# State-space chunks of a decoder layer: phase factors in two buffers, a new spread of the side steps, another order of the memory panels

**Profiler page.** One profiled execution on the slowest core, in us unless ns is written; L12 is line 12 of the kernel. 1 busy time (PEld: TensorE's weight loads), 2 busy tenths in 40 slices (PEclk: granted clock), 3 DMA queues, 4 the chain that ended last, 5 costly groups with the idle time before them and its releaser, 6 DMA issues.

```text
span 2548.6 us, 38150 instructions; the slowest of 8 cores (2522.9 to 2548.6 us)
## 1 busy us (share of the span) xinstructions
PE 2236.6 (88%) x14408; PEld 1239.2 (49%) x14408; DVE 848.9 (33%) x1398; ACT 549.0 (22%) x978; POOL 443.8 (17%) x368
## 2 busy tenths in 40 slices
PE   4796578877777776989999999999999999999998
PEld 2354344444444444555655445644654465446543
DVE  4552754544464143333222342111111111111133
ACT  5551231112121173333111122100110011001111
POOL 5674522444440000100000000000000000000000
PEclk9897788889898888999999999999999999999999
DMA  9647222322224843974834443323432344234431
GB/s 248 199 144 158 44 60 57 81 61 49 61 65 108 170 80 54 158 128 82 216 67 84 83 83 67 67 50 67 83 69 50 69 87 71 50 72 81 70 112 83
DMA packets 55873, 235.03 MB, mean 92 GB/s; under 512 B 8320, under 2 KB 22912, under 8 KB 33536
## 3 DMA queue, kind: packets, MB, share of 16 engines
q0 software_dynamic: 23616, 153.66, 34.2%
q1 hardware_dynamic: 30928, 72.65, 8.8%
q10 hardware_dynamic: 1152, 6.29, 0.6%
HBM read 359.68 MB, written 27.59 MB: 152 GB/s over the span
## 4 chain that ended last, share of the span: by engine, by line
PE 73%; DVE 12%; DMA 7%; issue 3%; ACT 3%; SPq 1%; POOL 1%; DVEq 0%; ACTq 0%; POOLq 0%
PE ps L743 68%; DVE arena L1384 7%; DMA arena<-tab_d 2%; DVE arena L1396 2%; DMA arena<-p_wo 2%; ACT arena L1096 1%; PE ps L802 1%; SPq L398 1%; PE ps L827 1%; DMA arena<-p_w 1%; DVE arena L1540 1%; POOL arena L568 1%; ACT L1096 1%; DVE ps L1384 1%; DMA arena<-p_v 1%
## 5 line engine op out<-in xcount | busy, mean ns | idle before, releaser
L743 PE MATMUL ps<-arena 128*128 128x432 bf16 (+4 forms) x11376 | 2061.3, 343 | 100.1 <-DVE arena L1384 36.1
L743 PEld LDWEIGHTS ps<-arena 128*128 128x128 bf16 x11376 | 1109.1, 99 | 1028.0 <-issue 170.9
L1384 DVE TENSOR_TENSOR arena<-arena,ps 128x512 f32<-128x512 f32 (+4 forms) x364 | 220.4, 606 | 879.3 <-PE ps L743 776.2
L1384 DVE TENSOR_TENSOR arena<-arena 128x432 bf16<-128x432 bf16 (+12 forms) x522 | 273.4, 524 | 504.1 <-ACT arena L1096 459.8
L568 POOL TENSOR_TENSOR arena<-arena 128x1152 f32<-128x1152 f32 (+4 forms) x136 | 267.0, 1963 | 247.9 <-PE ps L802 149.1
L1096 ACT ACTIVATE arena<-ps 128x432 bf16<-128x432 f32 (+3 forms) x216 | 104.3, 492 | 786.1 <-PE ps L743 786.1
L1096 ACT ACTIVATE arena<-ps,arena 128x432 f32<-128x432 f32 (+4 forms) x240 | 131.5, 560 | 570.3 <-PE ps L743 523.4
L557 POOL DMA_DIRECT2D arena<-p_w x64 | 33.8, 529 | 985.7 <-PE ps L743 857.1
L1096 ACT ACTIVATE arena<-arena 128x1 f32<-128x1 f32 (+8 forms) x150 | 124.6, 856 | 208.8 <-DVE arena L1384 157.6
L1396 DVE SCALAR_TENSOR_TENSOR arena<-arena 128x2048 bf16<-128x2048 f32 (+2 forms) x45 | 103.9, 2309 | 6.5 <-PE ps L743 1.6
L1099 ACT COPY arena<-ps 128x1024 bf16<-128x1024 bf16 (+7 forms) x132 | 72.7, 584 | 146.8 <-PE ps L743 111.1
(11 more groups left out here) (78 smaller groups left out, 513.6 us busy)
## 6 DMA issues: line engine op xcount, KB each, us to landing
arena<-p_w POOLq DMA_DIRECT2D x64, 1024.0 KB, 8.2
arena<-p_gate POOLq DMA_DIRECT2D x24, 1024.0 KB, 9.8
arena<-xm SPq DMA_DIRECT2D x18, 1024.0 KB, 13.9
y<-arena SPq DMA_DIRECT2D x9, 1024.0 KB, 3.9
arena<-xp SPq DMA_DIRECT2D x8, 1024.0 KB, 9.1
arena<-ck POOLq DMA_DIRECT2D x16, 512.0 KB, 13.2
arena<-cv POOLq DMA_DIRECT2D x16, 512.0 KB, 17.6
arena<-p_wo POOLq DMA_DIRECT2D x8, 1024.0 KB, 21.2
```

Source lines behind the costliest of these rows:

```text
L743: inst = E.matmul(bank(b)[:, 0:n], lhs(kc), rhs(kc), start=kc == 0, stop=kc == KC - 1)
L1384: E.tensor_tensor(out, a, b, op).then_inc(s_dve, did('dve', *name))
```

**Timings so far.**

| | us |
|---|---|
| median of the executions | 2547.06 |
| the profiled execution: its own time | 2550.11 |
| its span, core 2, the slowest of 8 (2522.9 to 2548.6) | 2548.6 |
| TensorE matmul busy | 2236.6 (88%) |
| VectorE busy | 848.9 (33%) |
| ScalarE busy | 549.0 (22%) |
| GpSimd busy | 443.8 (17%) |

**Reference program.**

```python
def s5_mixer(u, h_re, h_im, A_re, A_im, log_dt, B_re, B_im, C_re, C_im, D_skip, glu_w, glu_b, ssm_proj):
    ...                                              # ZOH: abr, abi, bbr, bbi
    bu_r = jnp.einsum('blgp,gnp->blgn', ug, bbr)
    bu_i = jnp.einsum('blgp,gnp->blgn', ug, bbi)
    bu_r = bu_r.at[:, 0].add(abr * hr0 - abi * hi0)
    bu_i = bu_i.at[:, 0].add(abr * hi0 + abi * hr0)
    ...
    _, _, hr, hi = lax.associative_scan(_ssm_combine, (a_r, a_i, bu_r, bu_i), axis=1)
    y = (jnp.einsum('blgn,gpn->blgp', hr, C_re) - jnp.einsum('blgn,gpn->blgp', hi, C_im)).reshape(bsz, L, S)
    y = y + D_skip * uf
    zg = jax.nn.gelu(y)
    zg = zg * jax.nn.sigmoid(zg @ glu_w + glu_b)
    return zg @ ssm_proj, hr[:, -1], hi[:, -1]

def decoder_layer(...):
    xn = rmsnorm(x, norm1_g)
    z = xn @ w_in                                    # u_pool | u_ssm | q | three gates
    y_pool, pool_new = pool_mixer(u_pool, ...)
    y_ssm, hr, hi = s5_mixer(u_ssm, ...)
    y_xa = memory_cross_attn(q, mem_k, mem_v, xa_wo) # mem_k, mem_v of the prompt: rmsnorm(mem) @ xa_wk, @ xa_wv
    merged = gates[:, :, 0] * y_pool + gates[:, :, 1] * y_ssm + gates[:, :, 2] * y_xa
    x = x + merged @ w_out
    return x + jnp.square(jax.nn.relu(rmsnorm(x, norm2_g) @ mlp_w1)) @ mlp_w2, ...
```

**Modification.**

1. `Tb` is split. The phase factors lie in two buffers `Rb[ch % 2]`, loaded for the next chunk in step 3 (once `Hprev` of the chunk before is done); the decays `rhot` keep one buffer, loaded in step 9 once the second scans are done (`scan`).
2. The sequence states lose their place in the resident memory: `h1a` is stored to scratch `h1_d` and comes back by chunk into `hso[ch % 2]`, with the initial states in `h0s[ch % 2]` (in f32; the bf16 copy `h0b` goes).
3. Side steps: 16 beside the pool projection as before, then 54 in the 48 units of the merge (every eighth unit takes two; TensorE does the second between the unit's two matmul groups), and 18 in the 24 units of `q` (three in each four).
4. Keys and values of the memory come a unit sooner (`K_AT`, `V_AT`: before, the last block was formed after `values(1)`, now ahead of it), the slots of the panels change order, and GpSimd issues one of them sooner. One value buffer of the sample attention, `Vs[1]`, moves to the room behind `zg`.

```diff
     zg_d = nc.dram_tensor('zg_d', [8, 128, NT], BF16, kind="Internal").ap()
+    h1_d = nc.dram_tensor('h1_d', [8, 128, 128], F32, kind="Internal").ap()
     mn_d = nc.dram_tensor('mn_d', [128, 4096], BF16, kind="Internal").ap()
...
         dg = alloc('S', [2, 128], BF16)
-        h1a = alloc('S', [8, 2, 4, 16])
-        h0b = alloc('S', [8, 2, 4, 16], BF16)
+        hso, h0s = [[alloc('S', [2, 4, 16]) for _ in range(2)] for _ in range(2)]
         s_a = top('S')
-        Tb = alloc('S', [3, 4, 128])
-        Rr, Ri, rhot = Tb[:, 0], Tb[:, 1], Tb[:, 2]
+        Rb = [alloc('S', [2, 4, 128]) for _ in range(2)]
+        rhot = alloc('S', [4, 128])
         St, Ht = alloc('S', [2, 4, 128]), alloc('S', [2, 4, 128])
...
         htb = alloc('S', [8, 4, 16])
+        h1a = alloc('S', [8, 2, 4, 16])
...
         back('S', s_c)
-        Vs = [alloc('S', [2, 1024], BF16) for _ in range(2)] + [KT.rearrange("p a b -> p (a b)").rearrange("p (a b) -> p a b", a=2)]
+        Vs = [alloc('S', [2, 1024], BF16), None] + [KT.rearrange("p a b -> p (a b)").rearrange("p (a b) -> p a b", a=2)]
         assert top('S') <= s_a
...
         zg = alloc('S', [8, NT], BF16)
+        Vs[1] = alloc('S', [2, 1024], BF16)
         assert top('S') <= s_b
...
         gated_panels('pool', 0, 'p_pp', R4)
-        for nm, slot in (('q0', 'R0'), ('q1', 'R1'), ('q2', 'R2'), ('k0', 'R3'), ('k1', 'R0'), ('q3', 'R1'), ('v1', 'R3'), ('v0', 'R2'),
-                         ('k2', 'R0'), ('v2', 'R2'), ('v3', 'R3'), ('k3', 'R1')):
+        for nm, slot in (('q0', 'R0'), ('q1', 'R1'), ('q2', 'R2'), ('k0', 'R3'), ('k1', 'R0'), ('v0', 'R1'), ('v1', 'R3'), ('q3', 'R0'),
+                         ('k2', 'R2'), ('k3', 'R1'), ('v2', 'R3'), ('v3', 'R2')):
             put((nm[0], int(nm[1])), 'p_' + nm[0], int(nm[1]), (slot,))
         for j in range(2):
-            put(('glu', j), 'p_glu', j, (('R0', 'R2')[j],))
-        R4 = ('R3', 'R1', 'R0', 'R2')
+            put(('glu', j), 'p_glu', j, (('R0', 'R1')[j],))
+        R4 = ('R3', 'R2', 'R0', 'R1')
         gated_panels('ssm', 1, 'p_sp', R4)
...
                 beside_pool[(i, g)] = len(beside_pool)
-        SM, SQ = 16, 64
-        K_AT = {4: (0,), 5: (1,), 7: (2, 3)}
-        V_AT = {6: 0, 7: 1}
+        beside_merge, beside_q = {}, {}
+        for p in range(48):
+            k = 16 + p + p // 8
+            beside_merge[divmod(p, 3)] = (k, k + 1) if p % 8 == 7 else (k,)
+        for t in range(24):
+            beside_q[divmod(t, 3)] = (70 + t // 4 * 3 + t % 4,) if t % 4 < 3 else ()
+        K_AT = {3: (0,), 4: (1,), 6: (2,), 7: (3,)}
+        V_AT = {5: 0, 7: 1}
...
 
-            def load_tab(ch):
+            def load_turns(ch):
                 E.wait_ge(sem('o_tab%d' % (ch % 2)), at('o_tab%d' % (ch % 2), ch))
-                load('tab', Tb.rearrange("p a b c -> p (a b c)"), tab_d[ch], ch)
+                load('turn%d' % (ch % 2), Rb[ch % 2].rearrange("p a b c -> p (a b c)"), tab_d[ch, :, 0:1024], ch)
+
+            def load_rho(ch):
+                load('rho', rhot.rearrange("p a b -> p (a b)"), tab_d[ch, :, 1024:1536], ch)
+
+            def load_h(ch):
+                load('h1_%d' % (ch % 2), hso[ch % 2].rearrange("p r g s -> p (r g s)"), h1_d[ch], ch)
+                load('h0_%d' % (ch % 2), h0s[ch % 2].rearrange("p r g s -> p (r g s)"), I['h0'][ch], ch)
...
                     if i == 4 and mc == 1:
+                        E.wait_ge(s_dve, at('dve', 'h1'))
+                        E.dma_start(out=h1_d.rearrange("c p n -> p c n"), in_=h1a.rearrange("p c r g s -> p c (r g s)")).then_inc(sem('o_h1'), did('o_h1', by=16))
                         E.wait_ge(s_act, at('act', 'read', 'T', 18, 0))
...
                     load('upre', upre, upre_d[ch + 1], ch + 1)
+                if ch < 7 and j == 3:
+                    if ch > 0:
+                        E.wait_ge(s_dve, at('dve', 'Hprev', ch - 1))
+                        E.wait_ge(sem('o_hs'), at('o_hs', ch - 1))
+                    load_turns(ch + 1)
+                    load_h(ch + 1)
                 if ch < 7 and j == 9:
-                    E.wait_ge(s_dve, at('dve', 'Hprev', ch))
-                    load_tab(ch + 1)
+                    E.wait_ge(s_dve, at('dve', 'scan', ch))
+                    load_rho(ch + 1)
                 if ch == 8 and j == 1:
...
                     E.wait_ge(s_dve, at('dve', 'hs', ch))
-                    E.dma_start(out=O['hs'][ch], in_=h1a[:, ch].rearrange("p r g s -> p (r g s)")).then_inc(sem('o_hs'), did('o_hs', ch, by=16))
+                    E.dma_start(out=O['hs'][ch], in_=hso[ch % 2].rearrange("p r g s -> p (r g s)")).then_inc(sem('o_hs'), did('o_hs', ch, by=16))
             for mc in range(8):
...
             E.wait_ge(s_pe, at('pe', 'u', 4, 7))
-            load_tab(0)
+            load_turns(0)
+            load_rho(0)
+            E.wait_ge(sem('o_h1'), 16)
+            load_h(0)
             load('upre', upre, upre_d[0], 0)
...
                         sem('o_p%d' % (i % 2)), did('o_p%d' % (i % 2), 'st', i, by=16))
-            for k in range(SM, SQ):
-                side(k)
+            for mc in range(16):
+                for g in range(3):
+                    for k in beside_merge[(mc, g)]:
+                        side(k)
             for mc in range(8):
                 for g in range(3):
-                    side(SQ + mc * 3 + g)
-                if mc == 3:
+                    for k in beside_q[(mc, g)]:
+                        side(k)
+                if mc == 2:
                     E.wait_ge(s_pe, at('pe', 'K', 7, 1))
...
                 for g in range(3):
-                    side(SM + mc * 3 + g)
+                    for k in beside_merge[(mc, g)]:
+                        side(k)
             for mc in range(8):
-                puts((2, 0, 1, 0, 1, 1, 2, 2)[mc])
+                puts((2, 0, 1, 0, 2, 1, 2, 1)[mc])
                 for g in range(3):
-                    side(SQ + mc * 3 + g)
+                    for k in beside_q[(mc, g)]:
+                        side(k)
...
                         group(banks, ('gate', nm, mc, gi), n, 16, lambda kc: gw[:, kc, (mc % 2) * 128:(mc % 2 + 1) * 128], lambda kc: xnT[:, kc, t0:t0 + n])
+                        if nm == 'pool' and len(beside_merge[(mc, gi)]) > 1:
+                            side(beside_merge[(mc, gi)][1])
                         if gi == 0:
...
                     C.name('pe', 'panel', bp)
-            gated_merge('pool', mixed, D4, lambda mc, gi: side(SM + mc * 3 + gi))
+            gated_merge('pool', mixed, D4, lambda mc, gi: side(beside_merge[(mc, gi)][0]))
 
...
                 for gi, (t0, n) in enumerate(TG):
-                    side(SQ + mc * 3 + gi)
+                    for k in beside_q[(mc, gi)]:
+                        side(k)
                     group(D4, ('q', mc, gi), n, 16, lambda kc: wt[:, kc, (mc % 2) * 128:(mc % 2 + 1) * 128], lambda kc: xnT[:, kc, t0:t0 + n])
...
                     values(V_AT[mc])
-                if mc == 7:
-                    keys(3)
...
                     gate('pool', mc, gi, bgate[:, mc:mc + 1])
-                    side(SM + mc * 3 + gi)
+                    for k in beside_merge[(mc, gi)]:
+                        side(k)
             def copy_k(j):
...
                     cp(qT[:, mc, t0:t0 + n], bank(bk('q', mc, gi))[:, 0:n], 'read', 'q', mc, gi)
-                    side(SQ + mc * 3 + gi)
+                    for k in beside_q[(mc, gi)]:
+                        side(k)
                 if mc in K_AT:
...
                         cp(Vb[:, mt, half * 512:(half + 1) * 512], bank(bk('V', half, mt)), 'read', 'V', half, mt)
-                if mc == 7:
-                    copy_k(3)
...
                 cmul(h1a[:, :, 0], h1a[:, :, 1], p8[0], p8[1], hall[:, :, 0], hall[:, :, 1], hta, htb)
-                cp(h0b, hall, 'h1')
+                C.name('dve', 'h1')
                 E.wait_ge(sem('c_cols'), 16 * 6)
...
                 if which == 'Xp':
-                    E.wait_ge(sem('tab'), at('tab', ch))
-                cmul(St[:, 0], St[:, 1], X(0, 0, 128), X(1, 0, 128), Rr, Ri, X(2, 0, 128), tq[1])
+                    E.wait_ge(sem('turn%d' % (ch % 2)), at('turn%d' % (ch % 2), ch))
+                R = Rb[ch % 2]
+                cmul(St[:, 0], St[:, 1], X(0, 0, 128), X(1, 0, 128), R[:, 0], R[:, 1], X(2, 0, 128), tq[1])
                 for p in range(4):
...
                 if j == 2:
+                    E.wait_ge(sem('rho'), at('rho', ch))
                     scans()
...
                     E.wait_ge(s_pe, at('pe', 'Xm', ch))
-                    tt(h1a[:, ch, 0], h1a[:, ch, 0], X(0, 128, 16), ALU.add)
-                    tt(h1a[:, ch, 1], h1a[:, ch, 1], X(1, 128, 16), ALU.add, 'hs', ch)
+                    h = hso[ch % 2]
+                    E.wait_ge(sem('h1_%d' % (ch % 2)), at('h1_%d' % (ch % 2), ch))
+                    tt(h[:, 0], h[:, 0], X(0, 128, 16), ALU.add)
+                    tt(h[:, 1], h[:, 1], X(1, 128, 16), ALU.add, 'hs', ch)
```

(18 more changed lines are left out.)

**Estimate beforehand.** With no engine full, a loop at each chunk's end (VectorE's Hprev, SyncE's table load, VectorE's turn, then y) was taken as the bound; 45 + 15 + 4 - 7 = 57 us saved gave 2490 us, range 2466 to 2518 us.

**Outcome.** Faster: a run takes 0.69% less time than it did.

| | before | after | ratio, 95% interval |
|---|---|---|---|
| median of the executions | 2547.86 us | 2529.35 us | 0.9931 [0.9907, 0.9955] |
| span of the profiled execution, slowest core | 2548.6 us | 2530.4 us | |

The account below looks back on a forecast made before the run.

Parts of the forecast that it names:

- 45 us saved on waits at the chunks' ends: At each chunk's end, two buffers take the table load out of the loop: about 45 us of TensorE's 61.0 us saved.
- 15 us by TensorE's clock: At y after long waits, three matmuls take 0.88 us against 0.53 us without a wait: about 15 us more saved.
- some 4 us by the panels: In the q stage, sooner panels take part of the 6.46 us wait for p_v: 4 us in the sum.
- 7 us given back by the denser merge: Six more side steps in the merge, shorter cover for VectorE and the values' last store uncovered: some 7 us back.
- shorter cover for VectorE: In the merge, doubled steps shorten the cover for VectorE in places: part of the some 7 us given back.
- the load would leave the loop: At each chunk's end, factors land half a chunk sooner and the turn follows Hprev at once: about 45 us saved.
- some 3 us in each of six or seven places: Gain from TensorE's clock at y where long waits go, given as about 15 us together.
- The way in which the prediction saw the kernel end slower: Denser merge makes VectorE's chain the limit, scratch loads queue, q stage waits for panels: about 2560 us, chance 0.04 slower.
- The scratch loads: Added loads queue behind weight panels, so each chunk loses the buffers' gain again; part of the about 2560 us case.

**Why the prediction was wrong.**

The prediction had the time at 2490 us (2466 to 2518): 45 us saved on waits at the chunks' ends, 15 us by TensorE's clock, some 4 us by the panels, and 7 us given back by the denser merge, 57 us in all. The measured time is 2529.35 us, against 2547.86 us before; by the ratio of 0.9931 it is 17.6 us less. The direction was right and the size was not. Two terms carry the 39 us that are missing, in about equal parts: six more side steps beside the merge took back some 25 us and not 7, and the buffers and the clock together gave 39 us and not 60.

**The main cause.** The change is two changes of opposite sign. Two buffers for the phase factors, with all else as before, take the kernel to 2506.75 us, 39 us faster than before. Spreading the side steps as 54 beside the merge and 18 beside `q`, put on top of that with the old panels, gives some 25 us back (2531.78 us; 2529.35 us with the new panels as well). Without the buffers the same spread, with the new panels, made the kernel 14 us slower than before (2559.16 us).

**The step that failed: what six more steps in the merge cost.** The prediction took 7 us for them, the doubled units and the last store together, without a sum. Call "merge" the time from the first gate of the pool's gated merge to the first copy of `q`, and "q stage" the time from there to the first scores of the attention, both as means of the 8 cores. From the kernel with the buffers alone to the one with the spread put on top, with the old panels in both, the merge went from 311.2 to 346.9 us, 35.7 us for six steps, and the q stage from 139.9 to 129.6 us, 10.3 us back: some 25 us net, as in the time of the whole. A step beside the merge is paid at nearly its chunk's rate: a chunk of ten steps, counted from one output `y` to the next, takes 65.8 us in the changed kernel, so six steps would be 6 x 6.58 = 39 us. Beside `q` the same six were worth 10 us. The rate is not exact: the same six steps cost 37.0 us with the new panels, 27.8 us without the buffers, and 29.2 us with the doubled units put elsewhere.

**Why at that rate.** The chunk took 65.9 us with ten units of the merge in it (the buffers alone), and 65.8 us with nine (the changed kernel). The units mostly fill time that VectorE's chain leaves: with ten, TensorE was busy 55.0 us and idle 9.8 us for each chunk of the merge (4.8 of them), with nine, busy 51.3 us and idle 13.2 us (5.4 of them): most of what a unit leaves free comes back as waiting. The chain of waits of the changed kernel, core 2 (start us, us, what; the short pieces left out), shows what TensorE waits for, from the turn of `Xm` to `y`:

```profile
587.86 0.71 DVE ps L1415
...
595.54 1.24 DVE arena L1572
596.87 2.91 DVE arena L1572
...
600.59 2.16 DVE arena L1415
...
606.29 0.71 DVE arena L1415
...
608.49 0.71 DVE ps L1415
609.30 0.70 DVE arena L1415
610.09 0.70 DVE arena L1415
610.89 0.71 DVE ps L1415
611.69 0.70 DVE arena L1415
612.49 0.70 DVE arena L1415
613.33 0.88 PE ps L857 x3
```

For 25.5 us (587.86 to 613.33) every piece of the chain, the short ones too, is VectorE's or its issue. Its six operations of a turn follow each other every 0.80 us. With four of the six left out of both turns of a chunk (8 x 0.80 = 6.4 us) the chunk fell from 65.8 to 61.3 us and the merge from 348.2 to 327.7 us, so VectorE's chain sets the pace, and most of what is cut from it comes off the chunk. The Trainium skill, page "VectorE: DVE Perf Modes", section on the TRN2 errata, gives (N+151)/0.96 ns for an fp32 `tensor_tensor` addition, 691 ns at 512 elements. The trace's 0.70 us for these operations, which also read PSUM, is close to it, but the chain pays 0.80 us for each.

**It is the count of steps, not only where the doubled ones lie.** The prediction named shorter cover for VectorE as the price of the doubled units. With five of the six pairs put on steps 5 and 6 of a chunk, off that chain, TensorE's waits for VectorE ahead of `y` fell from 29.7 to 14.4 us (means of the cores), but those ahead of `Xp` and `Xm` rose from 13.8 to 22.5 us and the chunk took 65.3 us. The merge was 7.8 us shorter but still 29.2 us longer than with the buffers alone, and the whole kernel took 2525.62 us, which its interval does not tell from the changed kernel's. So the shorter cover is worth about the 7 us that the prediction gave for everything; what it left out is the price of the six steps as such. Other places for the pairs were not tried, nor fewer than six of them.

**The buffers: mechanism right, two sizes off.** The prediction said that the load would leave the loop and the turn follow `Hprev` at once; the trace shows 0.8 us between them, where VectorE idled 10.24 us for the load before. The 45 us were worked out from the slowest core, where TensorE's waits for VectorE ahead of `y` came to 61.0 us. With the buffers alone these waits fell to 18.2 us on that kernel's slowest core, 42.8 us less and close to the 45, but over the 8 cores the mean fell from 54.2 to 19.0 us, 35 us. The clock's 15 us were too much; "some 3 us in each of six or seven places" is not that sum either, but 18 to 21 us. The granted clock did rise, from 0.87 to 0.92 over the cores before to 0.93 to 0.94 with the buffers alone (380 to 690 us). But TensorE's busy time in merge and q stage together, for the same matmuls, fell only from 388.5 to 382.1 us, some 6 us, while its idle time fell from 102.3 to 69.1 us (means of the cores). So buffers and clock were 60 us by the prediction and 39 us by the run.

**Panels.** The 4 us expected of them are not shown: with the old order the changed kernel took 2531.78 us against 2529.35 us, and the intervals of the two ratios overlap for the most part. They are not excluded either: on cores 0 to 3, whose clock was not lowered in either profiled execution, the q stage took 126.7 us with the new order and 129.9 us with the old, and the rest from the first scores on 1660.8 against 1665.6 us.

**The other side.** The way in which the prediction saw the kernel end slower, VectorE's chain as the limit of a denser merge, is what happened, without reaching that end: the chunk still fell from 72.8 to 65.8 us. The scratch loads were not part of it; a single wait of 3.1 us for the decays is all that the slowest core's trace shows of them. Why a step costs less beside `q` than beside the merge was not tried, nor how many units a chunk must have before TensorE sets its length.

**What to carry to other kernels.**

When a chain through another engine sets the period of a side job, a step moved into that stage can cost nearly its share of the period, not its own duration, and filler taken out of the period saves little: six steps cost 28 to 37 us here, in four pairs of kernels, and the chunk took as long with nine units (65.8 us) as with ten (65.9 us). Test the parts of a change one by one before they are judged together; here one part was worth 39 us and another took 25 of them back. And read a wait over all cores before it is put into a sum: the slowest core's 61.0 us stood for a mean of 54.2 us, and the saving was 42.8 us by the slowest cores and 35 us in the mean.

**What the runs showed of the hardware.**

Two scans of the same size take 2.56 us at one place and 4.23 us at another. In the changed kernel, core 2, the slow pair runs while GpSimd is at work, the fast one while it is not:

```profile
593.26 8.92 POOL L596 TENSOR_TENSOR arena<-arena 128x1152 f32<-128x1152 f32 x3
...
595.54 4.23 DVE L1572 TENSOR_TENSOR_SCAN arena<-arena 128x512 f32<-128x512 f32 x2
...
613.84 2.56 DVE L1572 TENSOR_TENSOR_SCAN arena<-arena 128x512 f32<-128x512 f32 x2
```

That puts 1.7 us more on VectorE's chain in such a chunk; no run took GpSimd's work away, so the cause is not shown. The Trainium skill, page "SBUF — State Buffer", section "Who interferes with whom", says that a VectorE instruction with two inputs in SBUF contends with a GpSimd instruction that reads SBUF, over ports that it calls an exclusive lock. These rows fit that.

TensorE's granted clock stood at 0.81 for a time on cores 6 and 7 of the changed kernel, between its two levels of 1.2 and 2.4 GHz (0.5 and 1.0). Busy time by engine, granted clock, DMA share and GB/s, 750 to 850 us of the changed kernel, core 6 and then core 1:

```profile
750.00:800.00 50.00, 48.33 (x324) 28.45 (x324) 19.36 (x39) 11.34 (x24) 1.59 (x3) 0.81 0.49 99
800.00:850.00 50.00, 50.00 (x323) 28.61 (x321) 5.98 (x11) 9.22 (x21) 3.18 (x6) 0.81 0.82 167
```

```profile
750.00:800.00 50.00, 47.93 (x391) 29.95 (x380) 18.45 (x33) 12.74 (x27) 2.11 (x4) 1.00 0.62 149
800.00:850.00 50.00, 47.44 (x324) 28.33 (x323) 7.79 (x14) 10.83 (x25) 3.16 (x6) 0.97 0.96 173
```

Core 6 did 647 matmuls in these 100 us and core 1 715, both nearly without a pause. The Trainium skill, page "TensorE: Matmul & The Clock Gate", part 1, names a third state, 13/16 of the full clock, for a whole die. The 0.81 agrees with the size; whether the four cores of the die went there together these rows do not tell.
